# Edge factors behind head 1's roundings, five more raw-weight buffers, and a final scaling split over two engines

**Profile.** The page is one execution under the profiler, slowest core; times in us unless marked ns, Lnnn a source line. Parts: engine busy times, 40 slices in busy tenths (PEclk is TensorE's granted clock), DMA queues, the critical chain, the costliest instruction groups (busy, mean ns, idle before and its releaser), DMA issues.

```text
span 521.9 us, 7051 instructions; the slowest of 8 cores (510.0 to 521.9 us)
## 1 busy us (share of the span) xinstructions
PE 491.4 (94%) x2734; PEld 421.5 (81%) x2734; DVE 349.2 (67%) x427; ACT 270.0 (52%) x413; POOL 79.4 (15%) x75
## 2 busy tenths in 40 slices
PE   0799999899999999999999999999999999999895
PEld 0588878699988899888998788888788858888783
DVE  0789986774066731687514766789747759998695
ACT  1792443241143310346324359865865669997682
POOL 0203425034122250152401300000000000000000
PEclk9999999899999999999999999999999999999998
DMA  6993608261242823435002959999994999999981
GB/s 160 270 307 119 191 1 271 57 196 51 73 128 79 282 77 122 117 126 176 29 0 41 304 144 263 317 323 337 327 322 130 304 309 304 324 311 297 317 317 47
DMA packets 64050, 102.67 MB, mean 197 GB/s; under 512 B 3177, under 2 KB 25066, under 8 KB 63890
## 3 DMA queue, kind: packets, MB, share of 16 engines
q1 hardware_dynamic: 63874, 102.14, 63.3%
q10 hardware_dynamic: 144, 0.09, 0.1%
HBM read 101.65 MB, written 0.56 MB: 196 GB/s over the span
## 4 chain that ended last, share of the span: by engine, by line
PE 73%; DVE 9%; DMA 9%; ACT 4%; issue 2%; SPq 2%; POOL 0%; DVEq 0%; ACTq 0%
PE bank L865 19%; PE bank L867 18%; PE bank L866 18%; DMA w_raw<-in_w_ff 6%; DVE w_lo L1627 5%; PE transpose_banks L900 3%; PE bank L1075 3%; PE bank L979 3%; DMA w_raw<-in_w_in 2%; SPq L733 2%; ACT w_hi L1282 1%; PE bank L961 1%; PE bank L888 1%; PE score_banks L945 1%; PE score_banks L946 1%
## 5 line engine op out<-in xcount | busy, mean ns | idle before, releaser
L1627 DVE TENSOR_TENSOR w_lo<-w_raw,w_hi 128x1024 fp32r<-128x1024 f32 x152 | 194.1, 1311 | 23.6 <-POOL w_hi L803 13.8
L1282 ACT ACTIVATE w_hi<-w_raw 128x1024 fp32r<-128x1024 f32 x110 | 111.4, 1053 | 19.2 <-DMA w_raw<-in_w_ff 11.2
L865 PE MATMUL bank<-w_hi,x_t_hi 128*128 128x256 f32 (+1 forms) x288 | 88.1, 306 | 0.5 <-DVE w_lo L1627 0.5
L867 PE MATMUL bank<-w_hi,x_t_lo 128*128 128x256 f32 (+1 forms) x288 | 84.9, 295 | 0.0
L866 PE MATMUL bank<-w_lo,x_t_hi 128*128 128x256 f32 (+1 forms) x288 | 84.9, 295 | 0.0
L865 PE MATMUL bank<-x_t_hi,w_hi 128*128 128x512 f32 x128 | 52.2, 408 | 20.4 <-DVE x_t_lo L1678 16.3
L803 POOL TENSOR_SCALAR w_hi<-w_raw 128x1024 fp32r<-128x1024 f32 x38 | 47.2, 1250 | 152.6 <-PE bank L867 118.2
L865 PEld LDWEIGHTS bank<-w_hi,x_t_hi 128*128 128x128 f32 x288 | 55.0, 191 | 3.3 <-issue 1.1
L866 PEld LDWEIGHTS bank<-w_lo,x_t_hi 128*128 128x128 f32 x288 | 55.1, 191 | 1.7 <-issue 0.5
L867 PEld LDWEIGHTS bank<-w_hi,x_t_lo 128*128 128x128 f32 x288 | 55.0, 191 | 1.3
L867 PE MATMUL bank<-x_t_hi,w_lo 128*128 128x512 f32 x128 | 51.2, 400 | 0.0
(11 more groups left out here) (219 smaller groups left out, 895.4 us busy)
## 6 DMA issues: line engine op xcount, KB each, us to landing
w_raw<-in_w_ff SPq DMA_DIRECT2D x64, 512.0 KB, 11.3
w_raw<-in_w_in SPq DMA_DIRECT2D x32, 512.0 KB, 8.1
w_raw<-in_w_gate SPq DMA_DIRECT2D x16, 512.0 KB, 6.8
w_raw<-in_w_ckv SPq DMA_DIRECT2D x16, 512.0 KB, 11.4
x_t<-in_x_keys_t SPq DMA_DIRECT2D x8, 512.0 KB, 12.4
bias_tile<-row_scratch SPq DMA_DIRECT2D x8, 512.0 KB, 5.0
w_raw<-in_w_a_proj SPq DMA_DIRECT2D x8, 512.0 KB, 6.5
w_raw<-in_w_b_proj SPq DMA_DIRECT2D x8, 512.0 KB, 11.8
```

What stands on the lines that cost most here:

```text
L865: mm(acc, ah, bh, start=start, stop=False)
L867: return mm(acc, al, bh, start=False, stop=stop)
L1282: A(WH[slot][:], WR[RAW[high][0]][:], ACT.Copy).then_inc(w_hi_act, 1)
L1627: V.tensor_tensor(WL[slot][:], WR[RAW[split][0]][:], WH[slot][:].bitcast(F32), ALU.subtract).then_inc(w_lo, 1)
```

**Starting point.**

- time, median of 3 runs: 522.22 us (521.37 to 522.33)
- profiled execution: its own time: 523.68 us
- its span on the slowest core (core 5): 521.9 us
- spans of cores 0 to 7: 510.7, 520.2, 521.4, 510.0, 510.3, 521.9, 519.7, 516.6 us
- TensorE busy: 491.4 us (94%)
- VectorE busy: 349.2 us (67%)
- ScalarE busy: 270.0 us (52%)
- GpSimd busy: 79.4 us (15%)
- moved by the transfer engines: 102.67 MB, mean 197 GB/s

**Computes.**

```python
# one layer: B=1, S=1024, D=1024, 8 differential heads, 4 cross heads, D_FF=4096, all float32
xn = rmsnorm(h, norm_mix_g);  proj = xn @ w_in              # u, q, k, v
y_a = multiscale_pool(u, w_pool_group, pool_scale) @ w_a_proj
#   trailing-window means over 2/4/8/16 tokens; the count at the sequence's start excludes padding
y_b = diff_attention(q, k, v, rel_bias, lam, ...) @ w_b_proj  # two softmax maps for each head
g_a, g_b = sigmoid(xn @ w_gate + b_gate)
h = h + (g_a * y_a + g_b * y_b) @ w_out
h = h + cross_attention(rmsnorm(h), rmsnorm(mem), w_cq, w_ckv, w_co)
h = h + square(relu(rmsnorm(h) @ w_ff1)) @ w_ff2
return rmsnorm(h, final_norm_g)
```

**Modification.** The edge factors are built after head 1's roundings, no longer before them. Five raw buffers are added in three pools: one at 124 KB, for units from `ck 1` on; two at 112 KB, from the fifth unit of the up projection on; two at 88 KB, from its ninth. To make room, `T32`, `PTH`, `PTL` and `FG` move. In the last norm, the first half of the residual is multiplied by the gain on VectorE while the second half of the down projection is still running; at the end ScalarE scales that half, and VectorE scales the second half as before.

```diff
     (14, 4, FIRST["up", 0] + 2, END, ("cv", 1, 3)),
+    (18, 1, FIRST["ck", 1], END, ("scores", HEADS - 1, 1)),
+    (19, 2, FIRST["up", 0] + 4, END, ("cross out", 1)),
+    (21, 2, FIRST["up", 0] + 8, END, ("co", 1, 3)),
 ]
...
-RAW_SLOTS = 18
+RAW_SLOTS = 23
...
-        T32 = at("scaled_t", [P, 2, HALF], 110 * KB)
-        PTH = at("cross_probs_t_hi", [P, 2 * CHEADS, P], 114 * KB, F32R)
-        PTL = at("cross_probs_t_lo", [P, 2 * CHEADS, P], 118 * KB, F32R)
-        FG = at("final_gain", [P, D], 122 * KB)
+        T32 = at("scaled_t", [P, 2, HALF], 104 * KB)
+        PTH = at("cross_probs_t_hi", [P, 2 * CHEADS, P], 112 * KB, F32R)
+        PTL = at("cross_probs_t_lo", [P, 2 * CHEADS, P], 116 * KB, F32R)
+        FG = at("final_gain", [P, D], 120 * KB)
...
-                             (offset_of["gates"], 2), (64 * KB, 4), (32 * KB, 4)):
+                             (offset_of["gates"], 2), (64 * KB, 4), (32 * KB, 4), (124 * KB, 1), (112 * KB, 2), (88 * KB, 2)):
...
             for i in range(2):
-                sp.wait_ge(out_ready, i + 1)
+                sp.wait_ge(out_ready[i], 1)
...
             for h in range(1, HEADS):
                 mask_bias(h)
+                high_parts(split_before_bias(h - 1), split_before_bias(h) if h < HEADS - 1 else HIGH_ACT)
                 if h == 1:
                     pool.wait_ge(rows_loaded, 16)
                     for i in range(HALO):
                         ins = nc.gpsimd.tensor_scalar(FIXA[:, :, i:i + 1], FIX[:, :, HALO - 1 - i:HALO - i], 1.0, 1.0,
                                                       ALU.mult, ALU.mult)
                     ins.then_inc(fix_set, 1)
-                high_parts(split_before_bias(h - 1), split_before_bias(h) if h < HEADS - 1 else HIGH_ACT)
...
             root("h3", C_H3, 1)
+            act.wait_ge(out_gained, 1)
+            act.wait_ge(rstd_ready, NORM["h3"])
+            A(NAT[1][:, 0:HALF], NAT[0][:, 0:HALF], ACT.Copy, scale=RS[:, C_H3:C_H3 + 1]).then_inc(out_ready[0], 1)
...
                 add_to_h("down", i, 15)
+                if i == 0:
+                    dve.wait_ge(final_gain_loaded, 16)
+                    dve.wait_ge(*in_sbuf("down", 0))
+                    V.tensor_tensor(NAT[0][:, 0:HALF], H[:, 0:HALF], FG[:, 0:HALF], ALU.mult).then_inc(out_gained, 1)
             rstd("h3", ("h3", 1), C_H3, 1, D, halves=True)
-            dve.wait_ge(final_gain_loaded, 16)
-            for i in range(2):
-                c = slice(i * HALF, (i + 1) * HALF)
-                V.scalar_tensor_tensor(out=NAT[1][:, c], in0=H[:, c], scalar=RS[:, C_H3:C_H3 + 1], in1=FG[:, c],
-                                       op0=ALU.mult, op1=ALU.mult).then_inc(out_ready, 1)
+            V.scalar_tensor_tensor(out=NAT[1][:, HALF:], in0=H[:, HALF:], scalar=RS[:, C_H3:C_H3 + 1], in1=FG[:, HALF:],
+                                   op0=ALU.mult, op1=ALU.mult).then_inc(out_ready[1], 1)
```

More of the change, by code:

```diff
@@ L667, in build @@
         ff_squared = sem("ff_squared")
-        out_ready = sem("out_ready")
+        out_ready = [sem(f"out_ready_{i}") for i in range(2)]
+        out_gained = sem("out_gained")
         edge = sem("edge")
```

**After the run.** Run time stayed within half a per cent, down by 0.42%.

The changed kernel takes 520.56 us (median of 15 runs, lowest 519.51) where the kernel before takes 522.33 us beside it. The ratio is 0.9958, with a 95% interval of 0.9943 to 0.9972: faster by 2.2 us, between 1.5 and 3.0 us. The forecast was 516.9 us, in a range of 514.8 to 519.6. In some executions, of any of these kernels, the cores of a die are granted a lower clock and the time is over 538 us; ratios leave those out, medians and the highest time of a run can hold them.

The account below looks back on a forecast made before the run. TensorE, busy nearly without a break from 310 us, was taken as the bound. On core 5, 2.1 + 1.3 + 1.5 + 0.4 = 5.3 us off 521.9 gives 516.6, plus 0.3: 516.9 us, range 514.8 to 519.6.

Parts of the forecast that it names:

- the buffers: Last layer, 480 to 500 us on the slowest core: five more raw buffers win back 1.5 us that TensorE starves.
- the gap in head 1: Core 5, head 1: with factors behind the roundings, about 2.1 us of TensorE's 2.46 us idle goes, plus 1.3 us clock dip.
- the next in line: Core 7, spanning 516.6 us already, has no such gap, gains mainly the tail and stands close behind core 5.
- such a gap elsewhere: Slower case, near 524 us: earlier transfers and shifted buffers open a new gap with clock dip on one core; slower 0.03.
- The start of the sum: Core 5's span of 521.9 us, from which 5.3 us are taken; the timed median is set 0.3 us above the span.
- The tail: End of kernel: two engines halve the 1.42 us of scalings, one queue still issues both stores in turn; gain 0.4 us.
- The multiply put ahead: Last projection: the added multiply of 0.7 us falls in VectorE's slack.
- the factors in their later place: After the rounding near 108 us, ahead of the windows: they run where GpSimd has just idled, at no price.

**Why the prediction was wrong.**

In what follows a late core is one whose first product comes at 14 us or later. The last layer is its up and down projections, from the first product to the last residual addition. The gap in head 1 is TensorE's wait for VectorE's remainder before head 2's keys.

**What moved the time was mainly the buffers.** With the five buffers and the moved tiles alone the kernel took 520.6 us in the mean, beside 522.3 us for the kernel before (ratio 0.9970, interval 0.9954 to 0.9987). The whole change has the ratio 0.9958 (0.9943 to 0.9972). The edge factors' new place alone gave 0.6 us (0.9963 to 1.0001), the split scaling alone nothing that the ratio can show (0.9991 to 1.0031).

**How they act.** By 420 us the queue of transfers had issued 19 to 21 units of the last layer on late cores with the buffers and 14 to 16 without, and the first of them left 25.1 us instead of 24.0 us ahead of its use. With the buffers alone the last layer took 95.0 us on late cores (4 cores), without them 96.3 us (16 cores). The prediction counted 1.5 us for the buffers, read from TensorE's idle time between 480 and 500 us, and 1.7 us were measured. The size was right, partly by luck: in that window the idle time of late cores fell by 0.8 us only (1.4 to 0.6 us), and on core 5, for which the sum was made, 1.3 of 1.5 us are left. The rest came from outside the window. When most units of the last layer brought only half of their bytes, the layer took 93.6 us on every core, against 93.6 to 98.8 us with all bytes, and the time fell by 4.7 us. So the idle time seen in one window is less than what the supply costs in all. With all bytes, late cores are fed at 306 to 344 GB/s between 480 and 500 us, with their transfer engines at a share of 0.96 to 1.02. The Trainium skill, "HBM Reference", section "Specifications (TRN2)", has two cores share a domain's bandwidth of about 716 GB/s; these rates lie under its half of 358 GB/s. That the pair is what shares was not tried.

**The step that failed: the gap in head 1, with its clock dip, was priced at 3.4 us on the slowest core.** Put right alone, it gave 0.6 us. What the step says of the place is borne out. On all 19 late cores with the factors behind the roundings the wait is at most 0.65 us, and no clock dip follows. Its size was wrong, for two reasons that the runs show and perhaps a third.

1. The gap is not there in every execution. Of 25 late cores with the factors ahead of the roundings 13 had a gap above 1 us and 12 had 0.64 us or less, and only 7 had the clock dip. The mean wait over those cores is 1.2 us, against 0.2 us with the factors behind. The prediction took the 2.46 us of one core in one execution for what always happens. What decides is how many roundings pass before the remainder. On the 10 cores with a gap of 2.0 to 2.8 us three roundings of GpSimd ran without a pause, of 1.05 us or so each, and the remainder ended only behind the third; on the 3 with a gap of 1.1 to 1.6 us it was two. Where one passed or none, the remainder took 1.2 to 2.1 us and the gap stayed at 0.64 us or less. On all 13 cores with a gap GpSimd came from the factors and found its weights already there. With the factors behind, it waited 1.4 to 3.9 us for the first weights on every late core, and its roundings, each started as its weights landed, left pauses in which the remainder could come in; that these pauses are what spares it is read from the traces and was not tried by itself. The Trainium skill, "SBUF — State Buffer", section "Who interferes with whom", says that a VectorE instruction with two inputs in SBUF contends with a GpSimd instruction that reads SBUF. The durations agree: on core 5 before, the remainder ended 1.1 us after the third rounding. The section also has it that the order of issue decides who blocks. The trace does not bear that out: the remainder began at 89.61 us, the second and third roundings at 90.38 and 91.41 us, and both went first.
2. The slowest of eight cores is replaced by another. The prediction added up the repairs of core 5, which indeed went from 521.9 to 517.4 us in the traces, and took core 7 at 516.6 us for the next in line. By its own prices it was not: core 2 (521.4 us, with a gap of 2.37 us, a clock dip and 0.6 us idle between 480 and 500 us) would have come down to some 517.0 us only, and core 6 (519.7 us, a gap of 1.09 us, no dip, 1.1 us idle) to 517.1 us, both above the 516.6 us that it gave core 5. And other waits come in their place. In the trace of the changed kernel core 0 is the slowest, at 520.2 us where it had 510.7 us before. It waited 2.5 us at 20 us and 2.25 us at 350 us, both behind weights that landed late, each with a granted clock near 0.7 behind it. The prediction named such a gap elsewhere as the way in which the change could end slower. That the change caused it is not shown: waits over 1.5 us near 20 us are found on 6 of 48 cores without the buffers and 10 of 40 with them, those near 350 us on one core of each kind.
3. Some of it may be given back in the last layer, though the runs do not show it. With the old buffers, late cores with a gap took 96.0 us there (9 cores) and those without one 96.6 us (7 cores); with the new ones 94.2 us (2 cores) and 95.9 us (5 cores). With half of the bytes it is 93.6 us either way. But with half of the bytes the factors' new place gave no more than with all of them, 0.3 us.

What the factors' place is worth on top of the buffers is not settled. Alone it gave 0.6 us, with half of the bytes in the last layer 0.3 us, and on a third chip the whole change has the ratio 0.9928 and the change without it 0.9959, with intervals that overlap.

**The start of the sum.** The profiled execution had a longest span of 521.9 us; the median of that span over 34 executions is 520.6 us, and the time is 1.76 us above it. The prediction set the median time 0.3 us above the span, though the profile gave both 523.68 us and 521.9 us for one execution. The two errors nearly cancel in the forecast, which is luck, but they hid that core 5 had had a bad execution, which the change could not take away twice.

**The tail.** 0.4 us were expected of the split scaling and some 0.15 us came. From the last residual addition to the end of the span it is 6.39 us with one engine and 6.41 us with two: the first store waits for one half in both, 3.1 us after the addition began, and only the second is issued faster, by 0.19 us. The time above the longest span is 1.6 us with two engines and 1.73 to 1.85 us with one. The multiply put ahead was free, as said, and the factors in their later place held up nobody, as said.

**What to carry to other kernels.**

When the time is that of the slowest of several cores, price a repair over many cores and executions, not on the one that was slowest: how often is the wait there, and who is next when it is gone. A stage in which the transfer engines are full and TensorE idles now and then costs more than its idle time in one window; compare its length between cores, the shortest shows what the arithmetic alone takes. Halving the last step on two engines gains little if the first half's store leaves no earlier than before.

**What the runs showed of the hardware.**

- From one execution to the next, cores change roles. The first product comes at 10 to 14 us on some and at 14 to 17 us on others. In 40 of 44 pairs of neighbours (0 and 1, 2 and 3, and so on, in eleven executions) one came before 14 us and the other after; which one it is changes.
- A VectorE instruction with two inputs in SBUF can be held up by several GpSimd roundings in a row: it took 1.23 us free of them and 3.5 to 4.3 us beside three of 1.05 us each that followed without a pause, though it had begun before the second and third of them.
- A wait of TensorE of 2 to 3 us is often followed by some 5 us at a granted clock of about 0.7 (a part of that time at 1.2 GHz, the rest at 2.4 GHz). It does not always follow: 7 of the 10 gaps of 2.0 to 2.8 us in head 1 had it, and none of the 3 of 1.1 to 1.6 us.
- The same kernel differs between chips by more than this change: 522.3, 524.7 and 526.3 us for the kernel before on three chips. On the third, the last layer took 97.6 us on the late cores even with the buffers.
- When its neighbour's loads end, a core is fed faster. Core 5 of the kernel before got 257 GB/s between 480 and 490 us, while core 4 got 312 GB/s, and 398 GB/s between 495 and 500 us, when core 4 was down to 75 GB/s.
